# A shorter router chain, a first gather in two banks, and products of the identity around the ranks, ahead of the first of 32 experts

### What does this kernel compute?

```python
def block(x, ...):
    y, s_new, pool_new = token_mix(rmsnorm(x, norm_mix), ...)
    x = x + y
    x = x + cross_attn(rmsnorm(x, norm_mem_q), mk, mv, w_mq, w_mo)
    x = x + moe(rmsnorm(x, norm_moe), w_router, b_router, w_up, b_up, w_down, b_down)
    ...
def moe(h, w_router, b_router, w_up, b_up, w_down, b_down):
    logits = (t @ w_router + b_router).astype(jnp.float32)
    top_v, top_i = lax.top_k(logits, TOP_K)          # 4 of 32
    gates = jax.nn.softmax(top_v, axis=-1)
    ...
        uu = xb @ w_up[eid] + b_up[eid]              # 1024 x 2048, 8 MB
        glu = jnp.minimum(uu[:, :D_FF], SWIGLU_LIMIT)
        lin = jnp.clip(uu[:, D_FF:], -SWIGLU_LIMIT, SWIGLU_LIMIT)
        act = glu * jax.nn.sigmoid(SWIGLU_ALPHA * glu) * (lin + 1.0)
        yb = act @ w_down[eid] + b_down[eid]         # 1024 x 1024, 4 MB
```

### What does the change do?

The router: mo7's last three blocks and the sums of the first seven columns change places, the logits are summed in their bank from the folded sums, column 7 and the last squares, and ScalarE takes the root from that bank. The four largest are marked with match_replace instead of an index search and comparisons; the triangular matrix gets 1023 on its diagonal, and the first one-hot matrix is built from the ranks in their bank. The first gather is done in two halves of the columns, in banks 7 and 6, as each tile of normalized tokens is there. PE multiplies the identity by itself four times ahead of the ranks and three times behind them. The order of experts 0 and 1 on PE changes, the weights of w_mo and of the first experts get other places and an earlier order of loads, and the last experts' slots are turned one step earlier. The diff, cut to its core:

```diff
+CHOSEN = 1024
+LOWEST = -3.0e38
...
-    t += [("mo7", "D"), ("rpart", "A"), ("x2_5", "A"), ("x2_6", "A"), ("router", "D"), ("x2_7", "A")]
+    t += [("rpart", "A"), ("mo7", "D"), ("router", "D"), ("x2_5", "A"), ("x2_6", "A"), ("x2_7", "A")]
...
-        wsq = reg(RD, 8192).rearrange("p (c k f) -> p c k f", c=4, k=KT)
...
+        sq_at = [RD + 2048 * c_ for c_ in range(4)] * 2 + [RA, RD, RA + 12288, RD + 4096]
+        sq_high = [RA + w for w in (0, 2048, 12288, 14336)] * 2 + [w + 2048 for w in sq_at[8:]]
+        wsq = [reg(w, 2048).rearrange("p (k f) -> p k f", k=KT) for w in sq_at]
+        wsqL, wsqH = [parts(w, 2048) for w in sq_at], [parts(w, 2048) for w in sq_high]
+        def square_in(g):
+            return (f"piece_in{g - 2}", 32) if g >= 8 else (f"wsq_in{g % 4}", 16 * (g // 4 + 1))
+        sq_behind = [None] * 4 + [f"out{2 * i + 1}" for i in range(4)] + ["mq3", "mq3", "mq7", "mq7"]
...
-            for i in range(3):
+            for i, (t0, n) in enumerate(TILES):
                 for hd in range(2):
-                    ins = pe.matmul(ps[64 * hd:64 * hd + 64, at_bank, :], OH[:, i, SLOTS * h:SLOTS * h + SLOTS],
-                                    Hm[:, i, 512 * hd:512 * hd + 512], start=(i == 0), stop=(i == 2))
+                    ins = pe.matmul(ps[64 * hd:64 * hd + 64, at_bank, :], OH[0:n, i, SLOTS * h:SLOTS * h + SLOTS],
+                                    Hm[0:n, i, 512 * hd:512 * hd + 512], start=(i == 0), stop=(i == 2))
             return ins
 
-        def gather_turn(pe, at_bank):
-            for q in range(4):
+        def gather_part(pe, i, f):
+
+            n = TILES[i][1]
+            for hd in range(2):
+                ins = pe.matmul(ps[64 * hd:64 * hd + 64, 7 - f, 256 * f:256 * f + 256], OH[0:n, i, 0:SLOTS],
+                                Hm[0:n, i, 512 * hd + 256 * f:512 * hd + 256 * f + 256], start=(i == 0), stop=(i == 2))
+            return ins
+
+        def gather_turn(pe, at_bank, quarters=range(4)):
+            for q in quarters:
                 ins = pe.transpose(ps[:, at_bank, 128 * q:128 * q + 128], XG[:, 128 * q:128 * q + 128], ident[:, :])
             return ins
...
         def moe_tensor(pe):
-            has(pe, "x2_7"), has(pe, "rank")
+            has(pe, "x2_7")
 
             pe.wait_ge(S("first_slots"), 1)
-            pe.wait_ge(S("Hm"), 3)
-            pe.wait_ge(S("moe_zero"), 2)
-            gather(pe, 7, 0).then_inc(S("gathered"), 1)
+            for i in range(3):
+                pe.wait_ge(S("Hm"), i + 1)
+                ins = gather_part(pe, i, 0)
+                if i == 2:
+                    ins.then_inc(S("first_half"), 1)
+                ins = gather_part(pe, i, 1)
+            ins.then_inc(S("gathered"), 1)
+            pe.wait_ge(S("first_half"), 2)
+            gather_turn(pe, 7, (0, 1)).then_inc(S("first_half"), 1)
             pe.wait_ge(S("gather_read"), 1)
-            gather_turn(pe, 7).then_inc(S("gather_turned"), 1)
+            gather_turn(pe, 6, (2, 3)).then_inc(S("gather_turned"), 1)
+            has(pe, "rank")
...
+            def gates_turn():
+                pe.wait_ge(S("gates"), 3)
+                for i, (t0, n) in enumerate(TILES):
+                    ins = pe.transpose(ps[0:96, 4, t0:t0 + n], gpad[0:n, i, :], ident[0:n, 0:n])
+                ins.then_inc(S("gates_turned"), 1)
+
+            def up(e, h, pair, c_):
+                pe.wait_ge(S(f"up{'AB'[h]}_in{c_}"), (pair + 1) * 16)
+                up_product(pe, (upA, upB)[h], 2 * c_, 2).then_inc(S("up_done"), 1)
+
+            def expert_0():
+                pe.wait_ge(S("first_half"), 4)
+                up(0, 0, 0, 0)
+                pe.wait_ge(S("tokens_in"), 1)
+                up(0, 0, 0, 1)
+                pe.wait_ge(S("slots"), 1)
+                gather(pe, 7, 1).then_inc(S("gathered"), 1)
+                up(0, 0, 0, 2)
+                pe.wait_ge(S("gather_read"), 2)
+                gather_turn(pe, 7).then_inc(S("gather_turned"), 1)
+                up(0, 0, 0, 3)
+
+            def expert_1():
+                pe.wait_ge(S("tokens_in"), 2)
+                pe.wait_ge(S("up_read"), 1)
+                up(1, 1, 0, 0)
+                turn(0)
+                gates_turn()
+                pe.wait_ge(S("Gm"), 3)
+                slots_turn(pe, 7, 0, 2).then_inc(S("slots_turned"), 1)
+                for c_ in range(1, 4):
+                    up(1, 1, 0, c_)
+                    if c_ == 1:
+                        pe.wait_ge(S("bias_low"), 2)
+                    else:
+                        pe.wait_ge(S("combined"), c_ - 1)
+                    down_bias(pe, c_ - 1).then_inc(S("combine"), 1)
+                pe.wait_ge(S("slots"), 2)
+                pe.wait_ge(S("slots_read"), 1)
+                gather(pe, 7, 0).then_inc(S("gathered"), 1)
+                pe.wait_ge(S("act"), 1)
+                down(0, 0)
+                pe.wait_ge(S("gather_read"), 3)
+                gather_turn(pe, 7).then_inc(S("gather_turned"), 1)
+                turn(1)
+                down(0, 1)
...
 
+            act.wait_ge(S("first_half"), 1)
+            act.activation(XG[:, 0:256], ps[:, 7, 0:256], ACT.Copy).then_inc(S("first_half"), 1)
             act.wait_ge(S("gathered"), 1)
-            act.activation(XG[:, :], ps[:, 7, :], ACT.Copy).then_inc(S("gather_read"), 1)
+            act.activation(XG[:, 256:512], ps[:, 6, 256:512], ACT.Copy).then_inc(S("gather_read"), 1)
+            act.wait_ge(S("top"), 1)
+            act.wait_ge(S("moe_zero"), 1)
+            for i, (t0, n) in enumerate(TILES):
...
         def moe_dve(dve):
-            def slots(halves, signals=(None, "slots")):
+            def slots(halves, signals=(None, "slots"), rank=rankx):
 
                 for h, (e, block) in enumerate(halves):
                     for i in range(3):
-                        r = rankx[:, i, e:e + 1] if isinstance(e, int) else rankx[:, i, bass.ds(e, 1)]
+                        r = rank[:, i, e:e + 1] if isinstance(e, int) else rank[:, i, bass.ds(e, 1)]
                         ins = dve.tensor_scalar(OH[:, i, SLOTS * h:SLOTS * h + SLOTS], iota[:, 0:SLOTS],
-                                                float(SLOTS * block + 1), r, ALU.add, ALU.is_equal)
+                                                float(SLOTS * block + CHOSEN), r, ALU.add, ALU.is_equal)
                     if signals[h]:
                         ins.then_inc(S(signals[h]), 1)
...
 
-            def tokens():
-                g = g_moe.rearrange("p (h q) -> p q h", h=2).unsqueeze(3).broadcast_to([P, 4, 2, SLOTS])
-                return dve.tensor_tensor(XTe, ps[:, 7, :].rearrange("p (q h s) -> p q h s", q=4, h=2), g, ALU.mult)
-
-            slots([(0, 0), (1, 0)], ("first_slots", "slots"))
+            def tokens(q0=0, q1=4, at_bank=7):
+                g = g_moe.rearrange("p (h q) -> p q h", h=2)[:, q0:q1].unsqueeze(3).broadcast_to([P, q1 - q0, 2, SLOTS])
+                return dve.tensor_tensor(XTe[:, q0:q1], ps[:, at_bank, 128 * q0:128 * q1].rearrange("p (q h s) -> p q h s", h=2, s=SLOTS), g,
+                                         ALU.mult)
+
+            rank = bank("rank", 96).rearrange("p (i e) -> p i e", i=3)
+            slots([(0, 0), (1, 0)], ("first_slots", "slots"), rank)
+            dve.tensor_copy(rankx, rank).then_inc(freed["D"], 1)
+            has(dve, "rank")
+            dve.tensor_scalar(nt1[:, :], top8[:, :, 0], -1.0, None, ALU.mult).then_inc(S("top"), 1)
             dve.tensor_reduce(nover, rankx.rearrange("p i e -> p (i e)"), AX.X, ALU.max).then_inc(S("rank_max"), 1)
+            dve.wait_ge(S("first_half"), 3)
+            tokens(0, 2).then_inc(S("first_half"), 1)
             dve.wait_ge(S("gather_turned"), 1)
-            tokens().then_inc(S("tokens_in"), 1)
+            tokens(2, 4, 6).then_inc(S("tokens_in"), 1)
 
             dve.wait_ge(S("gate_e"), 3)
             for i, (t0, n) in enumerate(TILES):
...
+            def load_square(g):
+                w = a[("w_out", "w_mq", "w_mo")[g // 4]]
+                load(wsq[g], w[g % 4], square_in(g)[0])
             def load_up0(i):
                 load(upA[:, 2 * i:2 * i + 2, :], up_src(0)[:, 2 * i:2 * i + 2, :], f"upA_in{i}")
-            has(sp, "oT3")
-            sp.wait_ge(S("hist_out"), 32)
-            for i in range(4):
-                has(sp, f"out{2 * i + 1}")
-                load(wsq[:, i], a["w_mq"][i], f"wsq_in{i}")
-            for i in range(4):
-                has(sp, f"mq{2 * i + 1}")
-                load(wsq[:, i], a["w_mo"][i], f"wsq_in{i}")
-            load_up0(2)
-            has(sp, "PV3")
-            sp.wait_ge(S("v_out"), 16)
-            sp.wait_ge(S("states_out"), 32)
-            for i in range(4):
+            def load_up1(i):
                 load(upB[:, 2 * i:2 * i + 2, :], up_src(1)[:, 2 * i:2 * i + 2, :], f"upB_in{i}")
             def load_down0(i):
                 load(wdn[:, 4 * i:4 * i + 4, :], down_src(0)[:, 4 * i:4 * i + 4, :], f"down_in{i}")
-            has(sp, "mo3")
```

(168 more changed lines are left out.)

106 lines of the change are left out of this document (50 added, 56 removed).

### Where does the old version spend its time?

One profiled execution on the slowest core, in us unless ns is written; L12 is line 12 of the kernel. 1 busy time (PEld: TensorE's weight loads), 2 busy tenths in 40 slices (PEclk: granted clock), 3 DMA queues, 4 the chain that ended last, 5 costly groups with the idle time before them and its releaser, 6 DMA issues.

```text
span 1192.4 us, 14623 instructions
## 1 busy us (share of the span) xinstructions
PE 1142.4 (96%) x5711; PEld 545.2 (46%) x5711; DVE 404.8 (34%) x710; ACT 306.6 (26%) x497; POOL 39.5 (3%) x92
## 2 busy tenths in 40 slices
PE   7999999989999999999999999999999998999995
PEld 5889699863333333333333333333333333333332
DVE  5445684623222313231333222222222222223134
ACT  6752543432111111112121111111111111111125
POOL 2005300000000000000000000000000000000000
PEclk9999999999999999999999999999999999999999
DMA  9930435498999999999999999999999999999994
GB/s 360 341 155 1 196 142 209 189 394 350 418 428 427 429 430 428 428 429 428 428 428 430 427 429 429 428 429 427 430 428 428 428 428 429 427 430 427 428 424 167
DMA packets 35793, 444.51 MB, mean 373 GB/s; under 512 B 4180, under 2 KB 4756, under 8 KB 8112
## 3 DMA queue, kind: packets, MB, share of 16 engines
q1 hardware_dynamic: 26704, 327.43, 65.7%
q10 hardware_dynamic: 7920, 113.27, 22.3%
q0 software_dynamic: 1136, 3.36, 0.7%
HBM read 440.31 MB, written 3.73 MB: 372 GB/s over the span
## 4 chain that ended last, share of the span: by engine, by line
PE 94%; ACT 2%; another core or an unknown queue 1%; DVE 1%; DMA 1%; issue 0%; SPq 0%; ACTq 0%; DVEq 0%
PE ps L459 38%; PE ps L473 18%; PE ps L333 15%; PE ps L436 7%; PE ps L466 3%; PE ps L480 2%; PE ps L481 2%; PE ps L442 2%; PE ps L451 1%; ACT roundedA L324 1%; DMA regionB<-in_w_mk 1%; PE ps L1868 1%; PE ps L1880 1%; PE ps L448 1%; PE ps L1654 0%
## 5 line engine op out<-in xcount | busy, mean ns | idle before, releaser
L459 PE MATMUL ps<-regionB,regionP 128*64 128x512 f32 x1024 | 235.1, 602 | 9.3 <-DMA regionB<-in_w_up 9.3
L459 PE MATMUL ps<-regionA,regionP 128*64 128x512 f32 x1024 | 228.0, 602 | 9.4 <-DMA regionA<-in_w_up 8.6
L473 PE MATMUL ps<-regionD,regionP 128*64 128x512 f32 x992 | 224.8, 595 | 0.0
L794 DVE TENSOR_TENSOR regionP<-ps,regionP 128x512 f32<-128x512 f32 x32 | 22.1, 691 | 391.1 <-PE ps L442 391.1
L459 PEld LDWEIGHTS ps<-regionA,regionP 128*64 128x64 f32 x1024 | 72.4, 138 | 153.7 <-issue 138.7
L459 PEld LDWEIGHTS ps<-regionB,regionP 128*64 128x64 f32 x1024 | 68.4, 137 | 139.7 <-issue 127.7
L473 PEld LDWEIGHTS ps<-regionD,regionP 128*64 128x64 f32 x992 | 68.5, 137 | 129.1 <-issue 129.1
L788 DVE SCALAR_TENSOR_TENSOR roundedP<-regionP,roundedP 64x512 fp32r<-64x512 f32 x62 | 43.8, 746 | 161.1 <-ACT roundedP L639 161.1
L436 PE MATMUL ps<-regionP 128*64 128x512 f32 x384 | 90.5, 607 | 1.2 <-DVE regionP L754 1.2
L660 ACT ACTIVATE regionP<-ps 128x512 f32<-128x512 f32 x31 | 18.5, 597 | 284.3 <-PE ps L436 284.3
L824 DVE TENSOR_TENSOR regionP<-ps,regionP 128x1024 f32<-128x1024 f32 (+1 forms) x48 | 58.5, 1218 | 89.2 <-PE ps L481 85.5
(11 more groups left out here) (304 smaller groups left out, 1127.7 us busy)
## 6 DMA issues: line engine op xcount, KB each, us to landing
regionA<-in_w_up SPq DMA_DIRECT2D x64, 2048.0 KB, 40.2
regionB<-in_w_up SPq DMA_DIRECT2D x64, 2048.0 KB, 42.7
regionD<-in_w_down ACTq DMA_DIRECT2D x54, 2048.0 KB, 14.7
regionD<-in_w_down SPq DMA_DIRECT2D x8, 2048.0 KB, 18.8
regionD<-in_w_mv SPq DMA_DIRECT2D x4, 1024.0 KB, 20.7
regionD<-in_w_out SPq DMA_DIRECT2D x4, 1024.0 KB, 11.3
regionD<-in_w_mq SPq DMA_DIRECT2D x4, 1024.0 KB, 4.9
regionD<-in_w_mo SPq DMA_DIRECT2D x4, 1024.0 KB, 4.8
```

Source lines behind the costliest of these rows:

```text
L459: ins = pe.matmul(ps[64 * half:64 * half + 64, n_, :], XTe[:, k % 4, k // 4, :], w[:, k, 1024 * half + 512 * n_:1024 * half + 512 * n_ + 512],
L473: ins = pe.matmul(ps[64 * n_:64 * n_ + 64, at_bank, :], rows[:, k, :], w[:, k, 512 * n_:512 * n_ + 512], start=(k == 0), stop=(k == KT - 1))
```

### How fast was the old version?

| what | before |
| --- | --- |
| median of 3 runs (lowest to highest) | 1193.44 us (1192.91 to 1193.49) |
| profiled execution, its own time | 1194.19 us |
| its span in the profile | 1192.4 us |
| PE busy | 1142.4 us (96%) |
| PE weight loads busy | 545.2 us (46%) |
| DVE, ACT, POOL busy | 404.8, 306.6, 39.5 us |
| bytes moved | 444.51 MB, mean 373 GB/s |
| chain that ended last, by engine | PE 94%, ACT 2%, DVE 1%, DMA 1% |

### Did it help?

Change in run time: +1.4%.

The changed kernel takes 1210.24 us (median of 4 runs, 1209.67 to 1211.81) against 1193.18 us before: a ratio of 1.0145, interval 1.0128 to 1.0163. It is slower by 17 us. The profiled execution took 1209.67 us, its span is 1207.9 us.

The account below looks back on a forecast made before the run. Transfers were taken to bound the kernel from the first expert on; 6.6 us ahead of the first up product plus 2.8 us from a filled dip made 9.4 us, so 1184 us, 1180.5 to 1188.5 in 8 of 10 cases.

Parts of the forecast that it names:

- From the first expert on, the transfers bound this kernel: Expert loop: PE busy only 286.57 of 300 us between 660 and 960 us, while the queues move 428 GB/s.
- The end follows the moment of the first up product: Whole expert loop: the end was to follow that product's start, 271.30 us before, and the stream's dips after it.
- the 264.7 that were forecast: Start of expert 0's up product: forecast at about 264.7 us, from 271.30 before.
- The terms ahead of the first expert: Router to first up product: logits 1.9 us, choice of four 1, rank comparison 0.4, first gather 2.6, its halves 0.7.
- the sum of 6.6 us: Ahead of expert 0: total forecast saving up to the first up product.
- The logits: Router: no longer waiting for partial sums to be copied and folded, they end at about 256.3 instead of 258.2, 1.9 us.
- the steps from the gather's end to the first up product: Ahead of expert 0: with the gather in two halves, these 2.1 us were to lose 0.7.
- The first gather: Ahead of expert 0: with PE kept busy, 5.38 us was to shorten by 2.6; normalized rows might hold its last third.
- The dip of 2.8 us that was to close behind expert 0: Transfers at 295 to 300 us, 187 instead of 428 GB/s: expert 1's first product directly behind expert 0 fills 1.2 MB.
- The strongest way to slower: Attention: two early 2 MB pieces delay it by their 9.8 us, and clock not kept up, 2.6 us: about 1196.
- the gain is not 9.4: Whole kernel: 9.4 us was the forecast total gain, 6.6 ahead of the first up product plus 2.8 for the dip.

### Why was the prediction wrong?

The main cause of the slowdown is an order in the expert loop that the forecast did not read. PE turns (transposes) an expert's gathered rows, and the rows of its up product once ScalarE has copied them. The changed kernel turns an expert's up rows right behind the turn of the gathered rows, ahead of the second half of the previous expert's down product. ScalarE copies the up rows between these two turns, 1.02 us, and PE now waits for it: 36.8 us in 31 waits, where the kernel before waited 1.8 us. With the turn put back behind that half, and all else of the change kept, the kernel takes 1188.92 us instead of 1210.24; with that order alone put into the kernel before, it takes 1206.2 instead of 1193.4.

Point by point:

- "From the first expert on, the transfers bound this kernel" was taken over from the kernel before to the changed one without being asked again: PE's own time per expert was left at its old value. This is the step that failed. For the kernel before, it holds of the queues, at 428 GB/s from 360 to 1150 us; but PE used weights loaded ahead and was busy for 300.00 of 300 us between 360 and 660, a stretch that the forecast did not quote. Its 11 waits for transfers in the loop began at 690.7 us and came to 17.9 us, about half a us per expert over 32 experts; behind three of them 16 products took 5.35 us instead of 3.65, 5.1 us more. A new wait of 1.2 us per expert uses all this up and makes PE the limit: with that order alone the waits for the copy grew by 34.5 us, which less 23.0 leaves 11.5 us, beside the 12.8 measured. In the changed kernel PE waits for no transfer in the loop. Two experts take it 58.3 us there (the up products of experts 2 and 30 begin at 315.53 and 1131.12 us), and their 25.2 MB (12 pieces of 2048 KB) would take the queues 58.8 us at 428 GB/s, by estimate. The two limits are so close that the queues look full up to 1050 us; only then do they run short of free buffers (376 GB/s from 1050 to 1150 us).
- "The end follows the moment of the first up product": that product began at 264.97 us, 6.3 us earlier, close to the 264.7 that were forecast, and the end moved 17 us the other way, for the same reason. What follows that product did not stay the same: in the profiles it takes 942.9 us instead of 921.1.
- The terms ahead of the first expert: the sum of 6.6 us measured 6.3, in part by luck. The logits were complete at 256.93 us, not 256.3 (258.2 before), 0.7 us less than forecast; the steps from the gather's end to the first up product gave 1.1 us instead of 0.7. The first gather took 2.96 us instead of 5.38, with the clock at full speed all through: 2.4 us, where 2.6 were forecast. The identity products are worth 1.3 us of this by the trace: without them, in the kernel with the turn put back, the granted clock stood at 0.50 from 260.2 to 263 us, after PE had stood idle for 1.70 us and, a product group later, again for 0.73 us, where it stood at 1.00 with them; the gather took 4.28 us, and the first up product began at 266.20 instead of 264.89 us. The times of the two kernels (1188.92 and 1190.59 us) are too close for their spread to tell them apart. The Trainium skill, in "TensorE: Matmul & The Clock Gate", section "What's actually happening", has the array's clock pass at 1.2 or 2.4 GHz by how busy PE has been. The rows agree: 0.50 with these idle times, 1.00 without them.
- The dip of 2.8 us that was to close behind expert 0 was a term set too high: from 265 to 315 us the queues moved 373 GB/s after and 370 before. The dip at 295 us became smaller (334 instead of 187 GB/s), but the buffers were now full ahead of the first product, and the queues stood nearly still from 265 to 270 us (138 GB/s). So even with the turn put back the gain is not 9.4 but 4.5 us: PE's last wait for a transfer ends at 1066.07 instead of 1071.26 us, 5.2 us earlier. How these 4.5 us are shared by the shorter chain and the earlier loads, no run takes apart.
- The strongest way to slower named two early pieces of weights ahead of the query weights, and the clock. Neither happened: by 360 us the queues had moved 274 GB/s on average instead of 266, 2.9 MB more; the last column of attention's output was complete at 254.7 us instead of 254.5, with the sums of the first seven columns now ahead of its last blocks; and the clock was kept up.

A second cost, of 8.2 us, hid behind the first. The changed gather multiplies only 64 rows for the third tile of tokens. With all 128 rows in the gather again and the new order of the turn kept, the kernel takes 1202.01 us instead of 1210.24. With the turn put back as well it takes 1188.88 us, as without that edit: where the transfers bind, this cost is hidden. In the trace the time stands at the two changes of shape in each gather: the first two products over 64 rows take 640 ns and the two behind them 589, and the first two over 128 rows that follow take 643 where the others take 592. What the engine does at a change is not shown. The Trainium skill, in "TensorEngine Tiling (Array Packing)", section "Key Properties", says that a change of the tiling mode drains the engine. The place of the extra time would fit it, but no run here takes the drain apart from anything else.

Put together, from the kernel before with the turn's order alone (12.8 us slower): the first up product comes 5.8 us earlier (264.97 instead of 270.79 us), the gathers take 8.2 us more, and from that product to the one of expert 2 it takes 1.8 us more by the changed order of experts 0 and 1 (49.97 us with the gather over all 128 rows, instead of 48.22). That makes 12.8 - 5.8 + 8.2 + 1.8 = 17.0 us, beside the 17 measured; runs of one kernel spread by 1 to 5 us, so the agreement to a tenth is chance.

### What carries over to other kernels?

- A loop bound by transfers can have a second limit close below it; read how far below (PE's waits for transfers, per turn of the loop) before any forecast says that its end follows the transfers. Here the waits came to half a us per expert.
- Read the order of instructions in the loop of a diff first, even where its title is about the stage ahead of the loop: 1.2 us times 31 outweighs 6 us once. Between a product and the turn of its copied result there should be other work of PE as long as the copy and whatever the copy itself waits for.
- Cutting the rows of a third of the gather's products from 128 to 64 gave no time here; the changes between the two shapes cost 8.2 us in all. The cost showed only where PE was the limit.

### What did the runs show of the hardware that was not expected?

- A change between products over 128 rows and over 64 rows, of 512 columns each, cost time, while the 64 rows saved none: the two products behind a change took 640 and 643 ns, the others 589 to 592, and a gather with two such changes cost 0.26 us (8.2 us in 31 gathers).
- PE's clock may fall within the expert loop, too. In the kernel before and in those with the turn put back, with and without the gather's 128 rows, the 16 products behind a wait for a transfer of at most 1.4 us took 3.65 us; behind waits of 2.2 us and more they took 3.65 us in some cases and 5.35 or 6.28 us in others. In the timeline of the kernel with both the turn and the gather's 128 rows put back:

```profile
889.89 3.65 PE L472 MATMUL ps<-regionA,regionP 128*64 128x512 f32 x16 [1.38 <-DMA regionA<-in_w_up]
922.32 5.35 PE L472 MATMUL ps<-regionB,regionP 128*64 128x512 f32 x16 [2.30 <-DMA regionB<-in_w_up]
```

The granted clock stood at 1.00 from 890 to 894 us and at 0.50 from 924 to 926 us, more than a us after the second of these waits had ended. The 31 waits of 1.2 us in the changed kernel left the granted clock at 1.00 from 360 to 1150 us.
